# Reordering the value products of the sample rows' attention: alternating between the two halves of the array's columns

**Trace summary.** The page is one execution under the profiler, slowest core; times in us unless marked ns, Lnnn a source line. Parts: engine busy times, 40 slices in busy tenths (PEclk is TensorE's granted clock), DMA queues, the critical chain, the costliest instruction groups (busy, mean ns, idle before and its releaser), DMA issues.

```text
span 828.2 us, 14809 instructions
## 1 busy us (share of the span) xinstructions
PE 725.9 (88%) x6414; PEld 428.5 (52%) x6414; DVE 362.8 (44%) x697; ACT 174.5 (21%) x391; POOL 93.6 (11%) x86
## 2 busy tenths in 40 slices
PE   6999999999998899779899943999999999999550
PEld 5777776777776677656445441334334334343220
DVE  1000259898567566347737367310001010012796
ACT  2322134433133333421400010011011110111111
POOL 0040000000000000023220001100000000003494
PEclk9999999999979999999999965999999999999865
DMA  5894211000250000000469404999999999998742
GB/s 189 290 366 142 61 52 51 25 1 2 92 152 17 4 4 4 3 2 2 71 265 419 177 14 178 343 392 421 426 415 416 426 425 419 428 408 290 281 165 102
DMA packets 35734, 164.34 MB, mean 198 GB/s; under 512 B 13509, under 2 KB 16069, under 8 KB 29269
## 3 DMA queue, kind: packets, MB, share of 16 engines
q1 hardware_dynamic: 27088, 132.68, 41.5%
q0 software_dynamic: 6192, 22.03, 7.2%
q10 hardware_dynamic: 2388, 8.68, 2.6%
HBM read 142.07 MB, written 21.35 MB: 197 GB/s over the span
## 4 chain that ended last, share of the span: by engine, by line
PE 75%; DVE 11%; DMA 5%; ACT 4%; issue 3%; POOL 2%; POOLq 0%; ACTq 0%; DVEq 0%
PE ps L1312 19%; PE ps L784 19%; PE ps L1335 8%; PE ps L1192 8%; DMA arena<-expert_rows,smalli 2%; PE ps L989 1%; PE ps L1298 1%; PE ps L803 1%; PE ps L1247 1%; DVE arena L1917 1%; PE ps L974 1%; POOL arena L655 1%; PE ps L858 1%; PE ps L1017 1%; PE ps L1009 1%
## 5 line engine op out<-in xcount | busy, mean ns | idle before, releaser
L1312 PE MATMUL ps<-arena 128*32 128x512 f32 (+2 forms) x896 | 170.2, 605 | 1.9 <-ACT arena L1644 1.9
L784 PE MATMUL ps<-arena 128*128 128x256 f32 (+1 forms) x640 | 163.7, 414 | 1.6 <-DVE arena L1735 1.6
L784 PEld LDWEIGHTS ps<-arena 128*128 128x128 f32 x640 | 120.8, 191 | 36.5 <-issue 1.9
L1312 PEld LDWEIGHTS ps<-arena 128*32 128x32 f32 (+2 forms) x896 | 59.5, 130 | 104.2 <-issue 101.7
L1335 PE MATMUL ps<-arena 128*32 128x512 f32 (+2 forms) x448 | 87.2, 600 | 0.7 <-ACT arena L1657 0.7
L2251 DVE TENSOR_TENSOR arena<-arena,ps 128x512 f32<-128x512 f32 x12 | 8.2, 686 | 146.4 <-PE ps L1312 146.4
L1192 PE MATMUL ps<-arena 128*128 128x512 f32 (+1 forms) x160 | 62.9, 594 | 0.0
L1335 PEld LDWEIGHTS ps<-arena 128*32 128x32 f32 (+2 forms) x448 | 29.3, 130 | 50.7 <-issue 49.6
L1192 PEld LDWEIGHTS ps<-arena 128*128 128x128 f32 (+1 forms) x160 | 26.0, 179 | 33.0 <-issue 32.4
L650 POOL DMA_INDIRECT arena<-x_rows,smalli x12 | 11.4, 946 | 268.6 <-PE ps L1298 185.0
L633 POOL TENSOR_TENSOR arena<-arena 128x512 f32<-128x512 f32 x4 | 5.0, 1261 | 324.1 <-ACT arena L1574 324.1
(11 more groups left out here) (376 smaller groups left out, 1017.9 us busy)
## 6 DMA issues: line engine op xcount, KB each, us to landing
arena<-in_w_gate SPq DMA_DIRECT2D x16, 2048.0 KB, 14.2
arena<-in_w_up SPq DMA_DIRECT2D x16, 2048.0 KB, 15.2
arena<-in_w_down SPq DMA_DIRECT2D x16, 2048.0 KB, 17.3
arena<-in_win SPq DMA_DIRECT2D x20, 512.0 KB, 3.7
expert_rows<-arena POOLq DMA_DIRECT2D x15, 512.0 KB, 11.8
expert_rows<-arena ACTq DMA_DIRECT2D x9, 512.0 KB, 10.7
arena<-in_wo SPq DMA_DIRECT2D x1, 4096.0 KB
arena<-in_x_prompt ACTq DMA_DIRECT2D x4, 512.0 KB, 6.8
```

Source lines behind the costliest of these rows:

```text
L784: ins = mm(ps[:, bank_of[part, ct], 0:n], ring[:, ct % RING, k, :], xT[:, k, lo:lo + n], start=k == 0, stop=k == KT - 1)
L1312: ins = mm(ps[lo:hi, bank, :], xgT[b % 2][:, k, lo:hi], W[x % PLACES][:, k, :], start=k == 0, stop=k == KT - 1)
```

**Starting point.**

| what | value |
|---|---|
| time, median of 3 runs | 829.42 us (828.49 to 831.53) |
| the profiled execution's own time | 830.33 us |
| its span | 828.2 us |
| TensorE busy | 725.9 us (88%) |
| VectorE busy | 362.8 us (44%) |
| ScalarE busy | 174.5 us (21%) |
| granted TensorE clock, mean of the execution | 0.943 |
| share of TensorE in the chain that ended last | 75% |
| share of VectorE in it | 11% |

**Task.**

```python
def window_attention_cached(q, k, v, ck, cv, sinks):
    B, S, H, G, Dh = q.shape          # 8, 8, 2, 4, 64
    W = ck.shape[1]                   # 128
    kall = jnp.concatenate([ck.astype(k.dtype), k], axis=1)
    vall = jnp.concatenate([cv.astype(v.dtype), v], axis=1)
    s = jnp.einsum("bqhgd,bkhd->bhgqk", q, kall).astype(F32) * ATT_SCALE
    ...
    p = sink_softmax(s, mask, sinks[:, :, None, None])
    o = jnp.einsum("bhgqk,bkhd->bqhgd", p.astype(v.dtype), vall)
    return o.reshape(B, S, H * G * Dh)
```

**Patch.** The loops of step 8 are nested the other way: the sequence outside, then the cached and the new values, and the two heads innermost. The 32 matmuls, their operands, their PSUM regions and their start and stop flags are the same; the order is another.

```diff
-                    for kv in range(2):
-                        r = slice(kv * 64, kv * 64 + 64)
-                        for b in range(NB):
-                            c = (kv * 2 + b // 4) * P + 32 * (b % 4)
-                            mm(ps[r, 5, b * 32:b * 32 + 32], vc[:, b, r], PT[:, 0, c:c + 32], start=True, stop=False)
-                            ins = mm(ps[r, 5, b * 32:b * 32 + 32], Vs[0:NS, r], PT[0:NS, 1, c:c + 32],
-                                     start=False, stop=True)
+                    for b in range(NB):
+                        for V, kb, rows in ((vc[:, b, :], 0, P), (Vs, 1, NS)):
+                            for kv in range(2):
+                                r = par_rows(kv)
+                                c = (kv * 2 + b // 4) * P + 32 * (b % 4)
+                                ins = mm(ps[r, 5, b * 32:b * 32 + 32], V[0:rows, r], PT[0:rows, kb, c:c + 32],
+                                         start=kb == 0, stop=kb == 1)
```

**Forecast.** The prediction took TensorE to bound the place of the change; 6.2 us from the stage and 1.1 us from the head sum made 7.3 us, of which 7 us reach the end: 822.4 us, range 819.8 to 826.0.

**Effect.** Faster: a run takes 0.64% less time than it did.

The changed kernel takes 825.02 us (median of 7 runs, 822.19 to 827.46), beside 830.02 us for the kernel before in as many runs. The ratio is 0.9936, with a 95% interval of 0.9919 to 0.9953: 3.9 to 6.7 us faster. The profiled execution took 825.02 us with a span of 823.0 us, against 830.33 us and 828.2 us before.

A forecast was written before the change was run, and what follows sets the result against it.

The forecast's parts named there:

- That the stage lies on the path to the end: Value products of the sample rows: all 9.2 us lie on the chain of waits, with VectorE idle for 9.1 us.
- Why the products were slow before: Value products: consecutive matmuls use the same column half, each waiting for the one ahead, 0.115 us a record at full clock.
- How fast the alternating products run: Changed stage, 64 records: 2.3 to 3.7 us, taken as about 3 us, so 6.2 us less.
- The lower bound: Pace of L1001's alternating matmuls with 64 columns: 0.036 us a record, 2.3 us for the changed stage's 64 records.
- The rival that the prediction named: Value products: halves don't overlap where 128-row and 64-row tiles follow; 9 us again, about 829 us; no-change chance 0.11.
- The clock: Behind the stage, over before the clock fell: first head sum at 0.86 us instead of 2.00, 1.1 us more gain.
- How much reaches the end: From the stage to the kernel's end: nearly all of the 7.3 us gain should arrive, taken as 7 us.

**Why the prediction was right, and what it had wrong.**

The kernel went from 830.02 to 825.02 us, a ratio of 0.9936 (0.9919 to 0.9953); 822.4 us were predicted, with a range of 819.8 to 826.0.

**The main cause.** The 32 narrow products of the stage ran one by one before, 0.23 us each, because the number of rows changed from 128 to 64 or back at every one. In the new order two products of equal row count stand side by side, one for each half of the columns, and the pair takes hardly longer than one did: 16 pairs in 3.79 us, 0.237 us a pair. This needs both parts of the change. The profile has two records for a product, and a record took 0.115 us before. With the same products added in an order that alternates the halves but also changes the number of rows each time, it took 0.114 us. With two products of equal row count one behind the other in the same half, it took 0.086 us. With both, it takes 0.059 us (3.79 us for 64 records).

The Trainium skill says in TensorEngine Tiling (Array Packing), section Key Properties, that different tiles of the array can load and multiply in parallel, and that a change of the tiling mode, not just of the tile, drains the engine. The traces here agree, if a change between 128 and 64 rows is taken as such a change of mode: with equal rows together, products that alternate between the halves took 2.11 us and products of one half 4.33 us, and a product behind a change of the row count took 0.23 us whether the halves alternated or not.

**That the stage lies on the path to the end: right.** VectorE waited 9.1 us for the head sums behind the stage, and waits 2.6 us for them now. From the start of the stage to VectorE's next work it is 6.53 us less, and from there to the end the two spans differ by 0.3 us.

**Why the products were slow before: wrong in part.** The prediction put the 0.115 us a record down to consecutive products using the same half of the columns, each waiting for the one ahead. Added once more in one half throughout, but with equal row counts together, the same products took 4.33 us for 64 records, 0.068 us each. So the half alone doesn't explain 0.115 us; the change of the row count at every product does.

**How fast the alternating products run: the term that was too large in its gain.** The prediction took 0.036 to 0.058 us a record, 2.3 to 3.7 us, and settled on about 3 us for the stage, a gain of 6.2 us. The stage took 3.79 us, just above the upper end, a gain of 5.43 us. The lower bound came from products of the RWKV stage that alternate between the halves too, of the rows as well as of the columns, but all have 64 rows. The stage here still changes its number of rows 15 times. Added once more with equal rows together and alternating halves, the same products took 2.11 us, 0.033 us a record, so that bound holds where the row count stays and doesn't apply where it changes.

**The rival that the prediction named,** that halves don't overlap where products of 128 and 64 rows follow one another, was right about such a change: across it they don't overlap. It didn't come to pass because the new order puts the two products of equal row count next to each other, so each has a partner. The prediction gave no reason of this kind for setting the rival aside, so that part was luck.

**The clock: right in size, with luck.** Before, the granted clock fell to 0.50 at about 225.8 us, 3.8 us after the stage began. At the full clock 32 products would have taken 7.36 us instead of 9.22, and the two head sums behind them took 2.33 us instead of 1.23. So 1.86 + 1.10 = 2.96 us of the 6.53 us are the clock's, and 7.36 - 3.79 = 3.57 us the order's. The prediction had the first head sum at 0.86 us in place of 2.00; it takes 1.05. It expected the stage to be over before the clock fell, but the new stage lasts 3.79 us, no less than the 3.77 us after which the old one lost the clock. With the alternating stage issued twice the clock fell 3.42 us after the first product, and the head sum took 2.00 us again. So neither the alternation nor the shorter stage makes the clock safe. That it was kept is seen in the one profiled execution of the changed kernel; whether the other six runs kept it isn't shown.

**How much reaches the end.** The prediction took 7 us of 7.3. Locally there were 6.53 us, within the interval of the measured difference (3.9 to 6.7 us). The 5.2 us between the two profiled spans are less because the first 16 matmuls of the projection took 6.58 us in one execution and 5.55 in the other, ahead of anything that the change touches. In seven traces of kernels that are alike up to there, the last of these 16 starts between 15.0 and 16.7 us. Whether the median of the runs is short of the local gain for the same reason, or because some runs lost the clock, isn't shown: only one execution of each kernel has a trace.

**What to carry to other kernels.**

With small matmuls on parts of the array, order them so that products of equal row count stand together, and alternate the column halves within such a group; alternating alone gained nothing here when the row count changed each time. The order with all 128-row products first, the halves alternating, took 2.11 us for the same 32 products where the changed stage takes 3.79 us; in the stage's place it wasn't run. When taking a pace from another line of the profile, check that its run of products holds the same shape throughout, not only that it alternates. A slow stretch of narrow matmuls can also lose the clock for the wide ones behind it, so shortening it may pay twice, but the second payment isn't sure: here the clock was kept over 3.79 us of such products in one execution and lost after 3.42 us in another.

**What the runs showed of the hardware.**

- The cost of a change between 128-row and 64-row products belongs to the whole array: it came also where each half kept its own row count for 16 products, with 0.114 us a record.
- In one half, with the row count kept, a further f32 product of 32 columns added 0.12 us, half of the 0.23 us of the first behind a change.
- The granted clock can fall under a TensorE that shows no idle time: when the alternating stage was issued twice, it fell after 3.42 us of unbroken products and was at 0.50 for the 5.71 us of the second stage.
